# High-part products first at the stage borders, and one slab split behind two additions

## What was changed

In the norm that ends the gated stages ffa, ffb and ffc, VectorE's last slab split comes behind two additions instead of ahead of them (`splits.upto(by)` is left out for the last unit, and `norm` gets the stage's shape `f`). At the start of mlp, ffa, ffb, ffc and ffd the first bank's products wait for the high part of `xt` only, do all that reads only high parts of it, and then wait for the low part; the product that would fill both halves of a bank in one instruction at k = 0 becomes two. The first `down` of each fused stage, and the last one of a tail by half, wait for the high part of `ht`, issue the two products that read it for all places, and then wait for the low part.

```diff
--- before.py
+++ after.py
@@ -917,10 +917,12 @@
                 xt_lo(n, 2)
                 xt_lo(n, 3)
 
-            def norm(n, src, factor):
+            def norm(n, src, factor, f=None):
 
                 add_acc(n, src, 0, factor, 1, False)
                 add_acc(n, src, 1, factor, 2, False)
+                if f is not None:
+                    splits.upto(split_by(src, f, f.chunks - 1, 1))
                 xt_lo(n, 0)
                 add_acc(n, src, 2, factor, 3, False)
                 xt_lo(n, 1)
@@ -997,7 +999,8 @@
                         elif stg is mlp:
                             splits.upto(by - 1)
                         hidden_lo(c, i)
-                        splits.upto(by)
+                        if not last or stg is ffd:
+                            splits.upto(by)
                         if stg is mixb and c + 1 < f.chunks:
                             normalize_v(c + 1, i)
 
@@ -1259,7 +1262,7 @@
             layer_rest(l1, n1, 0, 2)
             layer_tile1(l1, n1, mlp, 2)
             fused(ffa, f_ffa, n1, gated_unit(ffa))
-            norm(n2, ffa, None)
+            norm(n2, ffa, None, f_ffa)
 
             def index(g):
 
@@ -1325,9 +1328,9 @@
                       lambda: evacuate(a_in, LAST_A, A_UNITS[LAST_A]))
             norm(n3, a_out, 1.0)
             fused(ffb, f_ffb, n3, gated_unit(ffb))
-            norm(n4, ffb, None)
+            norm(n4, ffb, None, f_ffb)
             fused(ffc, f_ffc, n4, gated_unit(ffc))
-            norm(n5, ffc, None)
+            norm(n5, ffc, None, f_ffc)
 
             def stats(n):
 
@@ -1481,6 +1484,10 @@
 
                 pe.wait_ge(n.xt_ready, n.groups + n.order.index((j, t)) + 1)
 
+            def x_hi_ready(n, j, t):
+
+                pe.wait_ge(n.hi_ready, n.groups + n.order.index((j, t)) + 1)
+
             def turn_rstd(n):
 
                 pe.wait_ge(n.rstd_ready, n.tiles + TT)
@@ -1552,6 +1559,42 @@
                             ins = nc.tensor.matmul(both, w[0], xt[:, :, k, tile], start=False, stop=t == 1)
                     return ins
 
+                def across_high_first(out, m, at):
+
+                    pe.wait_ge(lo_done, m + 1)
+                    for k in range(4):
+                        nc.tensor.matmul(out[:, 0:SEQ], col(m, k, at, P)[1], xt[:, 0, k, :], start=k == 0, stop=False)
+                    x_ready(norm, 0, 0)
+                    x_ready(norm, 0, 1)
+                    for k in range(4):
+                        w = col(m, k, at, P)[0]
+                        if k == 0:
+                            nc.tensor.matmul(out[:, 0:SEQ], w, xt[:, 0, k, :], start=False, stop=False)
+                            nc.tensor.matmul(out[:, SEQ:N], w, xt[:, 1, k, :], start=False, stop=False)
+                        else:
+                            nc.tensor.matmul(halves_of(out), w, xt[:, :, k, :], start=False, stop=False)
+
+                def across_tile_high_first(out, m, at, t, ks):
+
+                    tile = slice(t * P, (t + 1) * P)
+                    both = halves_of(out)[:, :, tile]
+                    for k in ks:
+                        if k % 4 == 0:
+                            pe.wait_ge(lo_done, m + k // 4 + 1)
+                        w = col(m + k // 4, k % 4, at, P)
+                        nc.tensor.matmul(out[:, tile], w[1], xt[:, 0, k, tile], start=t == 0 and k == 0, stop=False)
+                    for j in range(ks[0] // 4, ks[-1] // 4 + 1):
+                        x_ready(norm, j, t)
+                    for k in ks:
+                        w = col(m + k // 4, k % 4, at, P)
+                        if k == 0:
+                            nc.tensor.matmul(out[:, tile], w[0], xt[:, 0, k, tile], start=False, stop=False)
+                            nc.tensor.matmul(out[:, SEQ:N][:, tile], w[0], xt[:, 1, k, tile], start=False, stop=False)
+                        else:
+                            ins = nc.tensor.matmul(both, w[0], xt[:, :, k, tile], start=False,
+                                                   stop=t == 1 and k == KD - 1)
+                    return ins
+
                 def up(c, i):
                     n = 2 * c + i
                     if n > 1:
@@ -1569,9 +1612,9 @@
 
                 def up_by_half():
 
-                    x_ready(norm, 0, 0)
-                    x_ready(norm, 0, 1)
-                    across(bank(0, 0), f.up[0], at_of(0, 0), range(4))
+                    x_hi_ready(norm, 0, 0)
+                    x_hi_ready(norm, 0, 1)
+                    across_high_first(bank(0, 0), f.up[0], at_of(0, 0))
                     turn_group(norm, 3)
                     across(bank(0, 1), f.up[0], at_of(0, 1), range(4))
                     across(bank(1, 0), f.up[0], at_of(1, 0), range(4))
@@ -1585,18 +1628,20 @@
 
                 def up_by_tile():
 
-                    x_ready(norm, 0, 0)
-                    x_ready(norm, 1, 0)
-                    for i, b in [(0, 0), (0, 1), (1, 0)]:
+                    x_hi_ready(norm, 0, 0)
+                    x_hi_ready(norm, 1, 0)
+                    across_tile_high_first(bank(0, 0), f.up[0], at_of(0, 0), 0, range(KD))
+                    for i, b in [(0, 1), (1, 0)]:
                         across_tile(bank(i, b), f.up[0], at_of(i, b), 0)
                     turn_group(norm, 2)
                     across_tile(bank(1, 1), f.up[0], at_of(1, 1), 0)
                     turn_group(norm, 3)
                     for j in range(2):
-                        x_ready(norm, j, 1)
+                        x_hi_ready(norm, j, 1)
                         for i in range(2):
                             for b in range(2):
-                                ins = across_tile(bank(i, b), f.up[0], at_of(i, b), 1, range(4 * j, 4 * j + 4))
+                                step = across_tile_high_first if (i, b) == (0, 0) else across_tile
+                                ins = step(bank(i, b), f.up[0], at_of(i, b), 1, range(4 * j, 4 * j + 4))
                             if j == 1 and i == 0:
                                 ins.then_inc(stg.unit_ready, 1)
                     ins.then_inc(slab_used, 2)
@@ -1609,12 +1654,34 @@
                     return product(acc[:, 2 * t + half, :], [ht[:, c % 2, part, q, t * P:(t + 1) * P] for part in range(2)],
                                    row(m, q % 2, half), c == 0 and q == 0, c == last and q == f.tiles - 1)
 
+                def down_high_first(c, q, places, ready=None):
+
+                    m = f.down[c] + q // 2
+                    count = 2 * c + (q if f.gated else q // 2) + 1
+                    pe.wait_ge(lo_done, m + 1)
+                    pe.wait_ge(stg.hi_ready, count)
+                    for t, half in places:
+                        x, w = ht[:, c % 2, 0, q, t * P:(t + 1) * P], row(m, q % 2, half)
+                        nc.tensor.matmul(acc[:, 2 * t + half, :], x, w[0], start=c == 0 and q == 0, stop=False)
+                        nc.tensor.matmul(acc[:, 2 * t + half, :], x, w[1], start=False, stop=False)
+                    pe.wait_ge(stg.ht_ready, count)
+                    for t, half in places:
+                        x, w = ht[:, c % 2, 1, q, t * P:(t + 1) * P], row(m, q % 2, half)
+                        ins = nc.tensor.matmul(acc[:, 2 * t + half, :], x, w[0], start=False,
+                                               stop=c == last and q == f.tiles - 1)
+                        if ready is not None:
+                            ins.then_inc(ready, 1)
+                    return ins
+
                 def downs(c, i):
 
                     for q in [i] if f.gated else [2 * i, 2 * i + 1]:
-                        for t in range(TT):
-                            for half in range(2):
-                                ins = down(c, q, t, half)
+                        if (c, q) == (0, 0):
+                            ins = down_high_first(c, q, [(t, half) for t in range(TT) for half in range(2)])
+                        else:
+                            for t in range(TT):
+                                for half in range(2):
+                                    ins = down(c, q, t, half)
                         if i == 1:
                             ins.then_inc(slab_used, 1)
                         if stg is mixb and q == 2 * i + (c == 0):
@@ -1623,11 +1690,10 @@
                 def tail_by_half():
 
                     rest = [(c, q) for c in ((last - 1, last) if f.gated else (last,)) for q in range(f.tiles)]
-                    for c, q in rest:
+                    for c, q in rest[:-1]:
                         for t in range(TT):
                             ins = down(c, q, t, 0)
-                            if (c, q) == rest[-1]:
-                                ins.then_inc(stg.acc_ready, 1)
+                    down_high_first(*rest[-1], [(t, 0) for t in range(TT)], stg.acc_ready)
                     for n, (c, q) in enumerate(rest):
                         ins = down(c, q, 0, 1)
                         if n == 1:
```

## What the kernel has to compute

```python
# first block
mix = hybrid_mixer(x, w_in, b_f, pool_w, pool_scale, w_out)      # attention and pooling
x = layer_norm(ALPHA * x + mix, ln1_g, ln1_b)
hid = jnp.square(jax.nn.relu(x @ w_mlp1))                        # "mlp", width 4096
x = layer_norm(ALPHA * x + hid @ w_mlp2, ln2_g, ln2_b)
# second block, two layers
def swiglu(x, w_in, w_out):                                      # "ffa" to "ffd", width 2816
    gate, up = jnp.split(x @ w_in, 2, axis=-1)
    return (jax.nn.silu(gate) * up) @ w_out
for i in range(2):
    h = h + 0.5 * swiglu(rmsnorm(h, norm_g[i, 0]), ffn_w_in[i, 0], ffn_w_out[i, 0])
    hn = rmsnorm(h, norm_g[i, 1])
    y = mixer_a(hn, ...) if i == 0 else mixer_b(hn, ...)         # attention; spatial gating, width 3072
    h = h + y
    h = h + 0.5 * swiglu(rmsnorm(h, norm_g[i, 2]), ffn_w_in[i, 1], ffn_w_out[i, 1])
return rmsnorm(h, final_g)
```

## Baseline

| what | value |
|---|---|
| time, median of 3 runs | 1369.92 us (1369.23 to 1369.97) |
| profiled execution: its time, its span | 1369.94 us, 1368.2 us |
| granted TensorE clock | 0.999 of full speed |
| TensorE busy (matmul) | 1357.3 us, 99% of the span |
| VectorE, ScalarE busy | 940.0 us (69%), 676.5 us (49%) |
| all TensorE idle with a named releaser | 3.3 us in four lines of the view of waits |
| share of the chain that ended last | PE 94%, DVE 3%, ACT 2%, issue 1% |
| DMA | 260.07 MB, 190 GB/s over the span |

### One profiled run, no edit

One profiled execution on the slowest core, in us unless ns is written; L12 is line 12 of the kernel. 1 busy time (PEld: TensorE's weight loads), 2 busy tenths in 40 slices (PEclk: granted clock), 3 DMA queues, 4 the chain that ended last, 5 costly groups with the idle time before them and its releaser, 6 DMA issues.

```text
span 1368.2 us, 18449 instructions
## 1 busy us (share of the span) xinstructions
PE 1357.3 (99%) x7478; PEld 1173.7 (86%) x7478; DVE 940.0 (69%) x1100; ACT 676.5 (49%) x837; POOL 50.2 (4%) x79
## 2 busy tenths in 40 slices
PE   9999999999999999999999999999999999999997
PEld 8888888888888899888888888888888888888886
DVE  7777555777666678767666676666768877676664
ACT  6535444464444542555444554445554444554442
POOL 1010000020000000020000000000000000000000
PEclk9999999999999999999999999999999999999999
DMA  8638555536555373346455355554473555465440
GB/s 312 245 133 297 197 195 200 188 130 254 199 188 184 126 274 124 124 170 246 185 187 189 148 217 194 196 193 185 159 272 117 222 202 198 154 245 186 185 154 31
DMA packets 38194, 260.07 MB, mean 190 GB/s; under 512 B 4416, under 2 KB 4592, under 8 KB 8416
## 3 DMA queue, kind: packets, MB, share of 16 engines
q1 hardware_dynamic: 34560, 244.50, 48.5%
q0 software_dynamic: 3552, 14.40, 3.0%
HBM read 257.81 MB, written 2.64 MB: 190 GB/s over the span
## 4 chain that ended last, share of the span: by engine, by line
PE 94%; DVE 3%; ACT 2%; issue 1%; POOL 0%; POOLq 0%; DVEq 0%; ACTq 0%
PE tp L1522 15%; PE mm L1522 14%; PE acc L1382 10%; PE acc L1384 10%; PE acc L1383 10%; PE tp L1529 8%; PE mm L1529 7%; PE mm L1382 5%; PE mm L1384 4%; PE mm L1383 4%; PE acc L1476 1%; ACT whi L552 1%; PE mm L1751 1%; PE mm L1548 1%; DVE wlo L828 1%
## 5 line engine op out<-in xcount | busy, mean ns | idle before, releaser
L828 DVE TENSOR_TENSOR wlo<-raw,whi 128x2048 fp32r<-128x2048 f32 x228 | 519.9, 2289 | 73.2 <-ACT whi L552 73.0
L552 ACT ACTIVATE whi<-raw 128x2048 fp32r<-128x2048 f32 x228 | 433.9, 1909 | 31.4 <-DMA raw<-slabs_dram 24.2
L1522 PE MATMUL mm<-xt,whi 128*128 128x512 f32 x896 | 234.6, 393 | 0.0
L1522 PE MATMUL tp<-xt,whi 128*128 128x512 f32 x896 | 234.0, 392 | 0.0
L1382 PE MATMUL acc<-whi,ht 128*128 128x512 f32 x576 | 226.9, 394 | 1.0 <-DVE ht L960 1.0
L1384 PE MATMUL acc<-whi,ht 128*128 128x512 f32 x576 | 224.3, 389 | 0.0
L1383 PE MATMUL acc<-wlo,ht 128*128 128x512 f32 x576 | 224.2, 389 | 0.0
L1522 PEld LDWEIGHTS mm<-xt,whi 128*128 128x128 f32 x896 | 160.4, 189 | 27.8 <-DVE hid L941 0.3
L1522 PEld LDWEIGHTS tp<-xt,whi 128*128 128x128 f32 x896 | 160.6, 189 | 27.6
L625 ACT ACTIVATE ht<-hid 128x256 fp32r<-128x256 f32 (+1 forms) x116 | 54.4, 469 | 166.9 <-DVE hid L1009 121.0
L1529 PEld LDWEIGHTS tp<-xt,wlo 128*128 128x128 f32 x896 | 123.0, 190 | 9.3
(11 more groups left out here) (212 smaller groups left out, 1500.9 us busy)
## 6 DMA issues: line engine op xcount, KB each, us to landing
raw<-slabs_dram SPq DMA_DIRECT2D x228, 1024.0 KB, 4.9
vec<-vectors_dram POOLq DMA_DIRECT2D x12, 512.0 KB, 5.2
raw<-first_dram SPq DMA_DIRECT2D x4, 384.0 KB, 5.0
raw<-first_dram SPq DMA_DIRECT2D x2, 768.0 KB, 8.0
tables_dram<-table_dram POOLq DMA_DIRECT2D x1, 1536.0 KB, 9.1
hlf<-slabs_dram SPq DMA_DIRECT2D x1, 1024.0 KB, 10.6
vec<-forget_dram POOLq DMA_DIRECT2D x1, 1024.0 KB, 9.3
h<-x_dram POOLq DMA_DIRECT2D x2, 512.0 KB, 6.3
```

Source lines behind the costliest of these rows:

```text
L552: nc.scalar.activation(whi[:, m % RING, :], raw[:, m % RAW, :], ACT.Copy).then_inc(hi_done, 1)
L828: nc.vector.tensor_tensor(wlo[:, m % RING, :], raw[:, m % RAW, :], whi[:, m % RING, :], ALU.subtract).then_inc(lo_done, 1)
L1522: ins = nc.tensor.matmul(halves_of(out), w[0], xt[:, :, k, :], start=k == 0, stop=k == KD - 1)
```

## On the chip

The edit hardly moved the run time (-0.21%).

| | before | after |
|---|---|---|
| median of 14 runs each | 1369.64 us (1369.2 to 1370.03) | 1366.7 us (1365.93 to 1367.62) |
| ratio after to before | | 0.9979, 95% interval 0.9972 to 0.9985 |
| profiled execution: span | 1368.2 us | 1365.0 us |
| granted TensorE clock | 0.999 | 0.999 |
| TensorE busy | 1357.3 us | 1355.0 us |

The kernel is 2.9 us faster, 0.21%. The clock, the traffic and the work of VectorE and ScalarE are the same, so what is gone is waiting.

The account below looks back on a forecast made before the run. TensorE was taken to bound the kernel nearly everywhere, busy for 99% of the span. 1.8 + 0.56 - 0.45 = 1.9 us, counted as 1.8, took 1369.92 to 1368.1 us, range 1366.5 to 1370.1.

Parts of the forecast that it names:

- Waits before down products: Five TensorE waits for ht, 1.0 us in total, each hiding about 0.16 us more: about 1.8 us removable.
- Waits before up products: Before the first up product, one wait for xt of 0.4 us plus 0.16 us hidden: 0.56 us removable.
- Cost of the cut products: Product cut in two at k = 0 adds about 0.11 us, twice in mlp and twice in ffa: 0.45 us.
- The moved split: Split of 2.29 us behind two additions removes no work, only lets additions keep up with TensorE 0.3 us earlier.
- The way to end slower: Later split holds back slab ring or xt's low part behind ffa, ffb, ffc: net +1.6 us, or 1371.5 us.

## Review

### Why the prediction was right, and where its sizes were off

The forecast was 1.8 us less, 1368.1 us in a range of 1366.5 to 1370.1 us, and most likely within 0.2% of before. Measured were 1366.7 us, close to the lower end of the range, 2.9 us or 0.21% less, which is just outside the 0.2% (the interval of the ratio, 0.9972 to 0.9985, holds both sides). The direction and the mechanism held; two terms of the sum were too small, by 0.4 and by 0.8 us.

**The main cause.** TensorE runs in program order and bounds the kernel. At eight places it stopped for VectorE's low part of an operand although products that need only the high part stood behind in its queue; doing those first lets it run on. The timelines give 3.07 us less from the first border on. Changing the up products alone gave 0.88 us, changing the down products and the place of the split gave 2.21 us, and together they are the whole.

**Waits before down products: 1.8 us forecast, 2.2 us measured.** The places were right, the first down of mlp and of ffa and the last one by half in ffa, ffb and ffc, and all five waits are gone. The term was mis-sized: the listed idle of 1.0 us was taken with 0.16 us more for each wait, the part that a record's modelled end covers. The trace shows a third part. At the end of ffb before, the product that had waited started at 772.05 and the next one 0.31 us later, where 0.23 us is usual:

```profile
771.49 0.39 PE L1384 MATMUL acc<-whi,ht 128*128 128x512 f32 x1
772.05 0.47 PE L1382 MATMUL acc<-whi,ht 128*128 128x512 f32 x1 [0.17 <-DVE ht L960]
772.36 0.39 PE L1383 MATMUL acc<-wlo,ht 128*128 128x512 f32 x1
```

So a stop costs the idle shown, 0.16 us under the modelled end and 0.08 us at the restart: 0.17 + 0.16 + 0.08 = 0.41 us there, and the tails of ffb and ffc gained 0.42 to 0.45 us each. Five times 0.08 us is the missing 0.4 us.

The Trainium skill, page "TensorE: Matmul & The Clock Gate", section "Step-by-step: what each phase is for", has the drain of one product overlap the fill of the next, which a product that stands alone can't hide, and gives about 216 ns for 512 columns in a stream. The traces here agree in kind: a record of 0.39 us, and the next start after 0.23 us. A step of 0.31 us stands behind the products that waited, but not only there: the product behind a group of transposes has it too, with no wait listed (772.44 to 772.75 after the change). What makes it longer was not taken apart.

**Waits before up products: 0.56 us forecast before costs, about 1.3 us measured.** Here the step that failed was to take the matmuls' view of waits as the full list of stops. It named one, at the start of ffa. Two more show only in the starts of the matmul records and in the waits of the weight loads, which name VectorE's low part of xt three times, 1.1 us in two and 0.5 us in one. The last product before mlp started at 95.22 and the first of mlp at 95.68, 0.46 us where 0.23 us is usual, and in the middle of ffa's first products the step behind the transposes took 0.72 us (286.55 to 287.27) where 0.36 us is usual. The listed one took 0.76 us (277.89 to 278.65) where 0.23 us is usual. With the slower step behind the wait they cost 0.23 + 0.08 = 0.31 us, 0.36 + 0.05 = 0.41 us and 0.53 + 0.08 = 0.61 us: an estimate of 1.33 us in all. The 0.08 us, measured at the down products, is borne out here within 0.01 us: the first eight pairs of products of mlp took 1.92 us (95.68 to 97.60), a later eight 1.85 us. Less 0.45 us for the cut products this is 0.88 us, which is what the run with the up products alone measured.

**Cost of the cut products: 0.45 us forecast.** It held: the additional 128-column product takes 0.11 us in the timeline, twice in mlp and twice in ffa. In ffb, ffc and ffd nothing waited before, and nothing was won or lost there.

**The moved split.** The forecast said that it removes no work and only lets the additions keep up with a TensorE that comes 0.3 us earlier. It held, with a TensorE 0.42 to 0.45 us earlier, and is worth more than it sounds: moved alone in the kernel before it changed nothing (1369.69 us beside 1369.39 us), but with the rest of the change and the split in its old place 1.2 us of the tails' 1.3 us were lost again to a new wait of TensorE for the sum h (0.7 us listed in three waits). The reason stands in the trace before: the split left the additions no slack. The first sum of h at the end of ffb was ready just when TensorE came for it, and the weight load of the transposes had already waited:

```profile
774.82 0.43 PEld L1476 LDWEIGHTS acc<-idf,h 128*128 128x128 f32 x4 [0.20 <-DVE h L889]
```

**The way to end slower**, the later split holding back the slab ring or xt's low part behind ffa, ffb and ffc, did not come. The first low part of xt did come later against the transposes ahead of it (at the border from ffb to ffc 2.14 us behind their start, 774.22 and 772.08, where it was 1.82 us before), but no wait for it is listed, for matmuls or for weight loads, and what was won by each border is still there at the next one.

### What to carry to other kernels

Where an in-order engine waits for the second half of an operand, put the products that need only the first half ahead of the wait, enough of them to cover the making of the second; here four products of 0.23 us covered the 0.43 us of VectorE. Then look at who comes next on the same chain: an engine that arrives 0.4 us earlier meets whatever long instruction of another engine was harmless until then, and that has to move too, or the gain is given back. Count stops by the distance from start to start against the usual step, not by the idle time of the matmuls, read the waits of the weight loads for who ended them, and compare two traces at fixed places of the program, since the opening alone shifted by up to 1.5 us between profiles.

### What the runs showed of the hardware

A stop of TensorE cost more here than its idle time in the matmul records: ahead of 512-column products about 0.16 us under the modelled end of the product before it, and a step of 0.31 us in place of 0.23 us behind the product that waited. The same 0.31 us stands behind a group of transposes, without a wait.

From the first transposes to the end TensorE's recorded busy time fell by 1.5 us (1267.16 to 1265.63), although seven products more ran there, four from the cuts in the stages by tile and three from those in the stages by half: time that was booked as busy had been waiting. The other 0.8 us of the fall from 1357.3 to 1355.0 us lies in the opening, which the change doesn't touch and where 0.8 us of waits are listed instead.
